# Doubling levels of a triangular inverse in an RWKV-7 mixer: two products and a transposition in place of three products

## The chip, the cores and the metric

The kernel runs on one core of one Trainium2 chip. The metric is the device time of one execution of the whole program in microseconds; a median of several executions is given, lower is better. One execution was taken by the hardware profiler, and all rows below come from it.

## What is computed

The reference is one step of a decoder layer for 512 prompt tokens and 8 decode tokens: a SwiGLU block, a mixing block, an output projection, a second SwiGLU block, with a layer norm after each. The mixing block has two parts side by side: differential attention (4 heads, for the decode tokens over 2048 cached positions) and an RWKV-7 recurrence over 8 heads of width 64:

```python
def step(S, inp):
    r_t, w_t, k_t, v_t, kk_t, b_t = inp
    sa = jnp.einsum('bhvk,bhk->bhv', S, -kk_t)
    S = (S * w_t[:, :, None, :] + sa[..., None] * b_t[:, :, None, :]
         + v_t[..., None] * k_t[:, :, None, :])
    return S, jnp.einsum('bhvk,bhk->bhv', S, r_t)
```

The kernel works the recurrence in 8 chunks of 64 tokens. In each chunk the part that runs token by token becomes a linear system with a unit lower triangular 64x64 matrix, 1 + T, so 8 heads x 8 chunks = 64 inverses of 64x64 are needed. T, the inverse and all products are in float32.

## The kernel before

**Trunk.** The two SwiGLU blocks, the input and the output projection stream weights through two raw buffers and multiply in three terms; this fills the time before about 635 us and after about 1040 us of the profiled span, and the change doesn't touch it.

**The mixing block** lies between. Heads go in pairs i = 0..3 (two heads on the 128 partitions), pairs in two phases: first (0, 1), then (2, 3). A phase has the stages opening, levels, solve, chain. In every stage each engine runs an instruction list of its own, written out by hand in the order in which it is to run (`*_tensor` for TensorE, `*_scalar`, `*_vector`, `*_pool`), and they meet by semaphores alone. TensorE's products go to a ring of four PSUM banks (`ring_order`): each job names its reader (ScalarE "s" or VectorE "v") and takes one bank or an aligned pair, and waits until the jobs that held its banks are read. `was_taken` waits for a job's reader, `take` for TensorE.

**Opening.** T and its transpose are made for both pairs and masked as VectorE takes them out (`masked_out`); the features are turned (`turned`, names tokA to tokV). In the second phase VectorE also finishes the output of the first phase's pairs (`finish_vector`, with a long reciprocal), from the jobs "gate" 0 and 1, which are the last ring jobs ahead of the first level.

**Levels.** The inverse P is built by doubling: five levels l = 0..4 for blocks of 2 to 32. GpSimd masks T for each level into EE (`opening_pool`, `level_pool`). TensorE multiplies Y = EE·P, ScalarE copies Y out, then Z = PT·Y and its transpose ZT = Y·PT, and VectorE subtracts them from P and from the transposed inverse PT. The last level makes ZT alone. Each product is `local`: 16 blocks of 64x64 (2 matmul records each, 32 in all) in one bank, left half and right half of the partitions by turns, so two of the four 64x64 quarters of the array are used.

Between the products of a level stand other things in every list: a tick of the prompt's attention (`attention_tensor`, two ticks to a level, numbered 0 to 11; from a tick's logits VectorE takes a maximum, ScalarE the exponential, VectorE scales, and the next tick transposes the result, line 1091), one or two groups of cached pages (`decode`; a group is four 256 KB loads into one of two buffers, asked for by SyncE once the group before the last is used), and in the first phase the features of the next two pairs: `exponents_vector` at the ends of levels 0 and 3, `keys_vector` at level 1, `features_vector` at level 2, with products "decay", "rate" and "keys" that ScalarE takes.

**Solve and chain.** UV, W and U are `local` products with the inverse; BW, RW, D and out follow (`gather`, which uses all four quarters, as `spread` does in the opening), then the states chunk by chunk.

## Time and profile before

| | us |
|---|---|
| median of 3 runs | 1560.46 |
| lowest, highest | 1551.54, 1562.74 |
| the profiled execution, its own time | 1551.59 |
| its span | 1549.8 |
| TensorE busy in the span | 1354.3 (87%) |
| VectorE, ScalarE, GpSimd busy | 591.4, 416.0, 112.3 |

The span runs from the first to the last instruction of the program; its own time has 1.8 us more around it. TensorE's busy share is high over the whole program because of the trunk; the mixing block has to be read by itself.

### The profile page before, as it was taken

What the parts mean: (1) busy time and instruction counts of PE and PEld (TensorE: products, weight loads), DVE (VectorE), ACT (ScalarE), POOL (GpSimd) and SP (SyncE); (2) the same over time, 40 slices, a digit from 0 to 9 for tenths busy, and PEclk for the clock granted to TensorE, in tenths of its full rate; (3) what the DMA queues carried; (4) which work ended last, traced back from release to release, by engine and by line L of the source; (5) the groups of instructions that cost most, each with busy time, mean ns of one, the idle gap of its engine ahead of it and who ended that gap; (6) DMA issues with size and microseconds to landing.
All of it is one profiled execution on the core that took longest, in us unless ns stands there. A gap on an engine that the chain in (4) does not pass through costs nothing.

```text
span 1549.8 us, 30839 instructions
## 1 busy us (share of the span) xinstructions
PE 1354.3 (87%) x12980; PEld 1207.1 (78%) x12980; DVE 591.4 (38%) x819; ACT 416.0 (27%) x619; POOL 112.3 (7%) x102
## 2 busy tenths in 40 slices
PE   7999999999799879788877888666889999999995
PEld 7999999999689758545455444346779999999995
DVE  4233232322456522334635423274553333322224
ACT  4222222112345311142312212032232322221123
POOL 0000000000000110212202221000200000000000
PEclk9999999999899989979878888887999999999998
DMA  5222221323243336635444476614312222213221
GB/s 192 107 83 81 108 81 41 109 75 101 109 145 117 111 107 198 187 100 152 129 138 139 137 205 190 186 63 165 109 34 104 81 97 92 81 48 102 77 73 55
DMA packets 55966, 174.70 MB, mean 113 GB/s; under 512 B 7105, under 2 KB 7362, under 8 KB 47298
## 3 DMA queue, kind: packets, MB, share of 16 engines
q1 hardware_dynamic: 53282, 168.88, 33.1%
q10 hardware_dynamic: 2592, 4.52, 0.8%
q8 instruction: 67, 1.10, 0.3%
q14 instruction: 25, 0.20, 0.0%
HBM read 163.61 MB, written 9.76 MB: 112 GB/s over the span
## 4 chain that ended last, share of the span: by engine, by line
PE 75%; DVE 10%; DMA 4%; SPq 4%; issue 3%; ACT 3%; POOL 0%; DVEq 0%; ACTq 0%
PE acc L269 60%; PE acc L1173 3%; SPq L1778 2%; PE acc L959 2%; SPq L1780 2%; DMA cache_pages<-in_cache_v 2%; PE acc L1022 2%; PE acc L362 1%; PE acc L1108 1%; DVE weights_lo L252 1%; PE acc L673 1%; DMA cache_pages<-in_cache_k 1%; DMA x_lo<-trunk_lo 1%; DVE scratch L1742 1%; PE acc L1111 1%
## 5 line engine op out<-in xcount | busy, mean ns | idle before, releaser
L252 DVE TENSOR_TENSOR weights_lo<-weights_raw,weights_hi 128x1024 fp32r<-128x1024 f32 (+2 forms) x186 | 207.1, 1123 | 521.1 <-ACT weights_hi L245 521.0
L269 PE MATMUL acc<-x_hi,weights_hi 128*128 128x260 f32 x1824 | 374.3, 287 | 27.6 <-DVE x_lo L422 15.3
L269 PE MATMUL acc<-x_hi,weights_lo 128*128 128x260 f32 x1824 | 370.0, 285 | 0.0
L269 PE MATMUL acc<-x_lo,weights_hi 128*128 128x260 f32 x1824 | 369.7, 284 | 0.0
L245 ACT ACTIVATE weights_hi<-weights_raw 128x1024 fp32r<-128x1024 f32 (+2 forms) x186 | 178.9, 967 | 601.5 <-PE acc L269 584.3
L269 PEld LDWEIGHTS acc<-x_hi,weights_hi 128*128 128x128 f32 x1824 | 284.7, 191 | 39.6 <-issue 35.7
L269 PEld LDWEIGHTS acc<-x_hi,weights_lo 128*128 128x128 f32 x1824 | 283.9, 190 | 0.0
L269 PEld LDWEIGHTS acc<-x_lo,weights_hi 128*128 128x128 f32 x1824 | 283.4, 190 | 0.0
L269 PE MATMUL acc<-hidden_hi,weights_hi 128*128 128x260 f32 x704 | 144.8, 287 | 12.0 <-DVE weights_lo L252 12.0
L269 PE MATMUL acc<-hidden_hi,weights_lo 128*128 128x260 f32 x704 | 144.0, 286 | 0.0
L269 PE MATMUL acc<-hidden_lo,weights_hi 128*128 128x260 f32 x704 | 143.7, 286 | 0.0
L269 PEld LDWEIGHTS acc<-hidden_hi,weights_hi 128*128 128x128 f32 x704 | 110.8, 192 | 12.9 <-issue 12.9
L269 PEld LDWEIGHTS acc<-hidden_lo,weights_hi 128*128 128x128 f32 x704 | 111.0, 192 | 0.0
L269 PEld LDWEIGHTS acc<-hidden_hi,weights_lo 128*128 128x128 f32 x704 | 110.7, 192 | 0.0
L1022 PE MATMUL acc<-cache_pages,query_columns 128*8 128x512 f32 x256 | 41.3, 731 | 23.6 <-DMA cache_pages<-in_cache_v 23.6
L375 POOL TENSOR_TENSOR scratch<-y_sum 128x520 f32<-128x520 f32 x3 | 4.8, 1589 | 748.6 <-DVE y_sum L321 748.6
L293 ACT ACTIVATE hidden_hi<-scratch 128x520 f32 (+1 forms) x44 | 28.1, 639 | 101.5 <-DVE scratch L304 101.5
L959 PE MATMUL acc<-cache_pages,query_columns 128*32 128x512 f32 x256 | 41.0, 725 | 11.4 <-DMA cache_pages<-in_cache_k 10.0
L307 DVE TENSOR_TENSOR hidden_lo<-scratch,hidden_hi 128x520 f32 (+1 forms) x44 | 30.8, 701 | 38.9 <-ACT hidden_hi L293 38.9
L318 DVE SCALAR_TENSOR_TENSOR y_sum<-x_hi,acc 128x520 f32 (+1 forms) x24 | 16.6, 691 | 74.9 <-PE acc L269 57.9
L269 PE MATMUL acc<-mixed_hi,weights_hi 128*128 128x260 f32 x128 | 28.4, 305 | 18.0 <-DVE mixed_lo L1746 13.5
L304 DVE TENSOR_TENSOR scratch<-scratch,acc 128x520 f32<-128x520 f32 x44 | 30.4, 690 | 32.9 <-PE acc L269 32.9
(260 smaller groups left out, 1350.0 us busy)
## 6 DMA issues: line engine op xcount, KB each, us to landing
cache_pages<-in_cache_k SPq DMA_DIRECT2D x128, 256.0 KB, 3.0
cache_pages<-in_cache_v SPq DMA_DIRECT2D x128, 256.0 KB, 3.0
weights_raw<-in_gate_up_a SPq DMA_DIRECT2D x22, 1024.0 KB, 4.8
weights_raw<-in_gate_up_b SPq DMA_DIRECT2D x22, 1024.0 KB, 4.8
weights_raw<-in_w_in SPq DMA_DIRECT2D x13, 1024.0 KB, 4.8
weights_raw<-in_down_a SPq DMA_DIRECT2D x8, 768.0 KB, 4.2
weights_raw<-in_down_b SPq DMA_DIRECT2D x8, 768.0 KB, 4.2
weights_raw<-in_down_a SPq DMA_DIRECT2D x8, 640.0 KB, 3.9
```

The costliest lines, as they stand in the source:

```text
L245: nc.scalar.activation(WH[pr.slot(k)][:, 0:nk, :], RAW[slot][:, 0:nk, P * (k % 2):P * (k % 2) + P], ACT.Copy).then_inc(split_hi, 1)
L252: nc.vector.tensor_tensor(WL[pr.slot(k)][:, 0:nk, :], RAW[slot][:, 0:nk, P * (k % 2):P * (k % 2) + P], WH[pr.slot(k)][:, 0:nk, :].bitcast( ...
L269: mm = nc.tensor.matmul(acc[s][:, a, 0:HALF], w[slot][:, t, :], x[:, k0 + t, HALF * a:HALF * a + HALF], start=begins and t == tiles[0] and ...
L293: nc.scalar.activation(HH[:, bass.ds(2 * (i - 1) + k - 2, 1), :], SCR[:, k:k + 1, :], ACT.Copy).then_inc(h_hi, 1)
L304: dve.tensor_tensor(halves(SCR[:, k, :]), halves(SCR[:, k - 2, :]), accv(k), ALU.mult).then_inc(hidden, 1)
L307: dve.tensor_tensor(HL[:, bass.ds(c, 1), :], SCR[:, k:k + 1, :], HH[:, bass.ds(c, 1), :].bitcast(f32), ALU.subtract).then_inc(acc_free[k], 1)
L318: nc.vector.scalar_tensor_tensor(out=chunk, in0=xh, scalar=coef, in1=accv(s), op0=ALU.mult, op1=ALU.add).then_inc(acc_free[s], 1)
L959: mm = nc.tensor.matmul(bank(DECODE_BANK)[32 * h:32 * h + 32, :], QZ[:, h, b, :], PG[k % RING_GROUPS][:, :, P * h:P * h + P], start=b == 0 ...
L1022: mm = nc.tensor.matmul(bank(DECODE_BANK)[32 * j:32 * j + 8, :], WZ[:, n, 8 * b:8 * b + 8], PG[k % RING_GROUPS][:, j, :], start=False, sto ...
L1173: mm = nc.tensor.matmul(one(name)[rows, 256 * h + 64 * j:256 * h + 64 * j + 64], lhs[rows, h, cols], rhs[rows, h, cols], start=True, stop= ...
L1778: pid = sp.value_load(TABLE[0:1, at:at + 1], min_val=0, max_val=POOL - 1)
L1780: sp.dma_start(PG[slot][:, n, :], cache[bass.ds(pid, 1), :, :].rearrange("a p n -> (a p) n"))\
```

## The change

- `local` is replaced by `crossed`: the 16 blocks of a product go to two banks, and each block's output lands on the partitions of its chunk's parity, so the four quarters of the array are used by turns, in the order of `spread`. Layouts alternate: what goes in by head comes out by chunk parity, and eviction puts it back (`crossing`, `by_parity`).
- T itself is multiplied, Y = T·P, and the level's mask is applied as Y is taken out. So VectorE takes Y out (with `level_mask`), where ScalarE did; GpSimd's masking (`opening_pool`, `level_pool`, EE) goes.
- ZT goes. Instead P is transposed at each level (`turned`, job "PT", 4 transposes into one bank) and ScalarE copies it to PT; Z is made at all five levels, and a sixth transposition stands in the solve after UV.
- In TensorE's list the two transpositions of a level stand right behind the two Y, ahead of the attention tick; by the ring, both use banks of the first Y and wait until VectorE has taken it. In VectorE's list the two evictions of Y stand at the head of a level, ahead of the tick's maximum.
- UV, W and U become crossed products with two banks; tokA is turned by `turned_crossed`, 8 matmuls against the identity for 4 transposes.

```diff
@@ ring_order
                 for l in range(N_LEVELS):
                     for i in two:
-                        add(("Y", l, i), "s")
+                        add(("Y", l, i), "v", 2)
+                    for i in two:
+                        add(("PT", l, i), "s")
...
                     for i in two:
-                        if l < N_LEVELS - 1:
-                            add(("Z", l, i), "v")
-                        add(("ZT", l, i), "v")
+                        add(("Z", l, i), "v", 2)
...
                 for i in two:
-                    add(("UV", i), "s")
+                    add(("UV", i), "s", 2)
+                for i in two:
+                    add(("PT", N_LEVELS, i), "s")
@@
-        def local(pe, name, lhs, rhs):
+        def crossed(pe, name, lhs, rhs):
 
             ring_free(pe, name)
-            for h in range(2):
-                for j in range(4):
-                    for p in range(2):
-                        rows, cols = slice(64 * p, 64 * p + 64), slice(64 * j, 64 * j + 64)
-                        mm = nc.tensor.matmul(one(name)[rows, 256 * h + 64 * j:256 * h + 64 * j + 64], lhs[rows, h, cols],
-                                              rhs[rows, h, cols], start=True, stop=True)
+            for k in range(4):
+                for r, q in ((0, 0), (1, 1), (0, 1), (1, 0)):
+                    rows, cols = slice(64 * r, 64 * r + 64), slice(P * k + 64 * q, P * k + 64 * q + 64)
+                    mm = nc.tensor.matmul(two_banks(name)[64 * q:64 * q + 64, r, 64 * k:64 * k + 64], flat(lhs)[rows, cols],
+                                          flat(rhs)[rows, cols], start=True, stop=True)
             ring_full(mm)
+
+        def crossing(name):
+            return two_banks(name)[:, :, 0:256].rearrange("p q (k n) -> p q k n", n=CH)
@@
+        def turned_crossed(pe, name, src):
+
+            ring_free(pe, name)
+            for j in range(4):
+                for q in range(2):
+                    at = CH * (4 * (j // 2) + 2 * q + j % 2)
+                    mm = nc.tensor.matmul(one(name)[64 * q:64 * q + 64, P * j:P * j + P], src[:, at:at + CH], const(C_ID), start=True,
+                                          stop=True)
+            ring_full(mm)
@@ levels_tensor
                 for i in two:
-                    pe.wait_ge(g("level_masked"), a * N_LEVELS + 2 * l + i - a + 1)
                     if l:
                         was_taken(pe, ("Z", l - 1, i))
                     else:
+                        was_taken(pe, ("TT", i))
                         pe.wait_ge(g("inverse_begun"), i + 1)
-                    local(pe, ("Y", l, i), EE[i % 2], PP[i % 2])
+                    crossed(pe, ("Y", l, i), TT[i % 2], PP[i % 2])
+                for i in two:
+                    turned(pe, ("PT", l, i), flat(PP[i % 2]))
...
                     was_taken(pe, ("Y", l, i))
-                    if l:
-                        was_taken(pe, ("ZT", l - 1, i))
-                    else:
-                        pe.wait_ge(g("turned_begun"), i + 1)
-                    if l < N_LEVELS - 1:
-                        local(pe, ("Z", l, i), PT[u], YY[u])
-                    local(pe, ("ZT", l, i), YY[u], PT[u])
+                    was_taken(pe, ("PT", l, i))
+                    crossed(pe, ("Z", l, i), PT[u], YY[u])
@@ levels_scalar
                 for i in two:
-                    copy_out(act, ("Y", l, i), flat(YY[i % 2]), one(("Y", l, i)))
+                    copy_out(act, ("PT", l, i), flat(PT[i % 2]), one(("PT", l, i)))
@@ phase_pool
-            opening_pool(pool, two)
-            level_pool(pool, two, 1)
             step_begin_pool(pool, a)
-            level_pool(pool, two, 2)
             step_end_pool(pool, a)
@@ levels_vector
             for l in range(N_LEVELS):
+                for i in two:
+                    name = ("Y", l, i)
+                    take(dve, name)
+                    was_read(nc.vector.tensor_tensor(by_parity(flat(YY[i % 2])), crossing(name), level_mask(l), ALU.mult), name)
                 for n, i in enumerate(two):
                     attention_max_vector(dve, 2 * l + n, a, b)
-                    for z, t in (("Z", PP), ("ZT", PT)):
-                        if (z, l, i) in JOB_AT:
-                            take(dve, (z, l, i))
-                            was_read(nc.vector.tensor_tensor(flat(t[i % 2]), flat(t[i % 2]), one((z, l, i)), ALU.subtract), (z, l, i))
+                    name, p = ("Z", l, i), by_parity(flat(PP[i % 2]))
+                    take(dve, name)
+                    was_read(nc.vector.tensor_tensor(p, p, crossing(name), ALU.subtract), name)
                     attention_weights_vector(dve, 2 * l + n, a, b)
```

## Rows read from the trace of the kernel before

**Rows 1.** Windows: us; PE, PEld, DVE, ACT, POOL busy; granted clock, DMA share, GB/s.

```profile
657.00:1011.00 354.00, 279.18 (x4243) 171.05 (x4244) 142.62 (x251) 86.46 (x177) 59.62 (x53) 0.84 0.51 153
```

**Rows 2.** Timeline of PE: start, length, engine, line, records; idle time before. Prices.

```profile
868.00 2.03 PE L1173 MATMUL acc<-inverse,level_e 64*64 64x64 f32 x64
...
778.08 0.69 PE L1185 MATMUL acc<-tokens_b,t_turned 64*64 64x64 f32 x32
778.60 0.65 PE L1185 MATMUL acc<-rb_turned,t_turned 64*64 64x64 f32 x32
...
825.29 0.63 PE L1193 MATMUL acc<-constants,a_features 128*128 128x128 f32 x4 [0.40 <-ACT scratch L1405]
825.76 0.60 PE L1193 MATMUL acc<-constants,b_features 128*128 128x128 f32 x4
```

**Rows 3.** Groups by line, evictions from PSUM: total us, mean ns.

```profile
L1399 ACT ACTIVATE level_y<-acc 128x512 f32<-128x512 f32 x24 | 14.3, 597 | 83.9 <-PE acc L1173 83.9
...
L1591 DVE TENSOR_TENSOR m_turned<-acc,constants 128x512 f32<-128x512 f32 x4 | 2.8, 690 | 14.1 <-PE acc L1162 14.1
```

**Rows 4.** Timeline of PE, first phase, where stages of the levels begin.

```profile
674.03 1.97 PE L1173 MATMUL acc<-level_y,inverse_turned 64*64 64x64 f32 x32
...
691.21 0.90 PE L1091 MATMUL acc<-constants,map 128*128 128x128 f32 x3 [2.22 <-DVE map L1151]
...
701.06 1.18 PE L1173 MATMUL acc<-level_y,inverse_turned 64*64 64x64 f32 x32
...
707.03 0.66 PE L1091 MATMUL acc<-constants,map 128*128 128x128 f32 x4
...
728.64 0.45 PE L666 MATMUL acc<-projected,lora_weights 64*128 64x260 f32 x1 [0.79 <-ACT level_y L1399]
...
743.87 0.38 PE L1091 MATMUL acc<-constants,map 128*128 128x128 f32 x2
...
754.43 0.90 PE L1091 MATMUL acc<-constants,map 128*128 128x128 f32 x3 [5.59 <-DVE map L1151]
```

**Rows 5.** Timeline of DVE, first phase: scaling, exponents, keys, scaling, exponents again.

```profile
680.05 1.37 DVE L1151 SCALAR_TENSOR_TENSOR map<-map,prompt_small 128x256 f32<-128x256 f32 x1
681.35 1.55 DVE L714 TENSOR_TENSOR_SCAN scratch<-constants,scratch 128x64 f32<-128x64 f32 x8
...
683.92 0.69 DVE L722 TENSOR_TENSOR scratch<-scratch 128x512 f32<-128x512 f32 x1
...
706.67 1.19 DVE L731 TENSOR_SCALAR scratch<-scratch 128x520 f32<-128x520 f32 x1
...
712.74 0.69 DVE L735 TENSOR_TENSOR projected<-y_sum,projected 128x520 f32<-128x520 f32 x1
...
741.38 0.48 DVE L1151 SCALAR_TENSOR_TENSOR map<-map,prompt_small 128x256 f32<-128x256 f32 x1
...
743.77 4.04 DVE L714 TENSOR_TENSOR_SCAN scratch<-constants,scratch 128x64 f32<-128x64 f32 x8
...
748.84 0.69 DVE L722 TENSOR_TENSOR scratch<-scratch 128x512 f32<-128x512 f32 x1
```

**Rows 6.** Timeline of ACT, first phase, from the keys' root to the exponential's end.

```profile
681.39 0.60 ACT L1436 ACTIVATE scratch<-acc 128x520 f32<-128x520 f32 x1
...
687.70 0.20 ACT L1133 ACTIVATION_READ_ACCUMULATOR map<-acc,prompt_small 128x1 f32 x1
```

**Rows 7.** Timeline of PE and DVE, opening of the second phase's levels.

```profile
851.16 3.54 PE L1173 MATMUL acc<-inverse,level_e 64*64 64x64 f32 x64 [4.47 <-DVE y_sum L1609]
...
854.63 0.70 PE L1083 MATMUL acc<-constants,projected 128*128 128x128 f32 x4
...
856.84 0.70 DVE L1609 TENSOR_TENSOR y_sum<-group_out,acc 128x520 f32<-128x520 f32 x1
```

**Rows 8.** Timeline of PE, groups of pages with what they waited for.

```profile
650.26 1.07 PE L959 MATMUL acc<-cache_pages,query_columns 128*32 128x512 f32 x8 [0.64 <-DMA cache_pages<-in_cache_k]
...
930.18 1.04 PE L1022 MATMUL acc<-cache_pages,query_columns 128*8 128x512 f32 x8
...
943.35 1.04 PE L1022 MATMUL acc<-cache_pages,query_columns 128*8 128x512 f32 x8 [0.83 <-DMA cache_pages<-in_cache_v]
```

More of the change, by code:

```diff
@@ L148, in layer @@
         mixing = ExitStack()
-        TT, MT, RBT, RKT, PP, PT, YY, EE, TB, TKK, TV = (
+        TT, MT, RBT, RKT, PP, PT, YY, TB, TKK, TV = (
             [sb(f"{n}{u}", [P, 2, 256], f32, mixing)[:, :, :] for u in range(2)]
-            for n in ("t_turned", "m_turned", "rb_turned", "rk_turned", "inverse", "inverse_turned", "level_y", "level_e",
+            for n in ("t_turned", "m_turned", "rb_turned", "rk_turned", "inverse", "inverse_turned", "level_y",
                       "tokens_b", "tokens_k", "tokens_v"))
@@ L562, in ring_order @@
                     for i in two:
-                        add((n, i), "s")
+                        add((n, i), "s", 2)
                 for i in two:
@@ L654, in masked, with level_mask @@
             return const(c, CH).unsqueeze(1).unsqueeze(1).broadcast_to([P, 2, 4, CH])
+        def level_mask(l):
+            return masked(C_LEV + CH * l)
         LW, AG, KN, CUM, DD, E1 = (SCR[:, n, :] for n in range(6))
@@ L1264, in opening_tensor @@
                 was_shifted(pe, 20 + i)
-                for n, src in (("tokA", FA[u]), ("tokB", FB[u]), ("tokK", FK[u]), ("tokV", pj(20 + i))):
-                    turned(pe, (n, i), src)
+                for n, src in (("tokA", FA[u]), ("tokB", FB[u]), ("tokK", FK[u]), ("tokV", pj(20 + i)[:, 0:SEQ])):
+                    (turned_crossed if n == "tokA" else turned)(pe, (n, i), src)
             decode(pe, 2)
@@ L1322, in solve_tensor @@
                 was_taken(pe, ("tokV", i))
-                local(pe, ("UV", i), MT[i % 2], TV[i % 2])
+                crossed(pe, ("UV", i), MT[i % 2], TV[i % 2])
+            for i in two:
+                was_taken(pe, ("Z", N_LEVELS - 1, i))
+                turned(pe, ("PT", N_LEVELS, i), flat(PP[i % 2]))
             step_tensor(pe, b, 0)
@@ L1328, in solve_tensor @@
             for i in two:
-                was_taken(pe, ("ZT", N_LEVELS - 1, i))
+                was_taken(pe, ("PT", N_LEVELS, i))
                 was_taken(pe, ("tokA", i))
-                local(pe, ("W", i), PT[i % 2], token_a(i))
+                crossed(pe, ("W", i), PT[i % 2], token_a(i))
             for i in two:
                 was_taken(pe, ("UV", i))
-                local(pe, ("U", i), PT[i % 2], YY[i % 2])
+                crossed(pe, ("U", i), PT[i % 2], YY[i % 2])
             attention_tensor(pe, 11, a, b)
@@ L1445, in solve_scalar @@
             for i in two:
-                copy_out(act, ("UV", i), flat(YY[i % 2]), one(("UV", i)), -1.0)
+                copy_out(act, ("UV", i), by_parity(flat(YY[i % 2])), crossing(("UV", i)), -1.0)
+            for i in two:
+                copy_out(act, ("PT", N_LEVELS, i), flat(PT[i % 2]), one(("PT", N_LEVELS, i)))
             attention_scalar(act, 10, a, b)
             for i in two:
-                copy_out(act, ("W", i), flat(TT[i % 2]), one(("W", i)))
+                copy_out(act, ("W", i), by_parity(flat(TT[i % 2])), crossing(("W", i)))
             for i in two:
-                copy_out(act, ("U", i), flat(MT[i % 2]), one(("U", i)))
+                copy_out(act, ("U", i), by_parity(flat(MT[i % 2])), crossing(("U", i)))
             attention_scalar(act, 11, a, b)
@@ L1493, in last_scalar @@
             act.wait_ge(g("states_out"), 4 * 32)
-        def opening_pool(pool, two):
-            for i in two:
-                u = i % 2
-                was_taken(pool, ("TT", i))
-                pool.tensor_tensor(heads(EE[u]), heads(TT[u]), masked(C_LEV + CH), ALU.mult).then_inc(g("level_masked"), 1)
-                pool_then(pool, pool.tensor_tensor(heads(PT[u]), heads(TT[u]), masked(C_LEV), ALU.mult))
-                pool.tensor_tensor(heads(PT[u]), masked(C_UNIT), heads(PT[u]), ALU.subtract).then_inc(g("turned_begun"), 1)
-        def level_pool(pool, two, l):
-            for i in two:
-                full(pool, ("Y", l - 1, i))
-                pool.tensor_tensor(heads(EE[i % 2]), heads(TT[i % 2]), masked(C_LEV + CH * (l + 1)), ALU.mult)\
-                    .then_inc(g("level_masked"), 1)
         def by_request(t):
@@ L1553, in phase_pool @@
                 features_pool(pool, nxt[0])
-            level_pool(pool, two, 3)
-            level_pool(pool, two, 4)
             step_begin_pool(pool, b)
@@ L1627, in levels_vector @@
             for l in range(N_LEVELS):
+                for i in two:
+                    name = ("Y", l, i)
+                    take(dve, name)
+                    was_read(nc.vector.tensor_tensor(by_parity(flat(YY[i % 2])), crossing(name), level_mask(l), ALU.mult), name)
                 for n, i in enumerate(two):
                     attention_max_vector(dve, 2 * l + n, a, b)
[L1630 to L1633 removed]
+                    name, p = ("Z", l, i), by_parity(flat(PP[i % 2]))
+                    take(dve, name)
+                    was_read(nc.vector.tensor_tensor(p, p, crossing(name), ALU.subtract), name)
                     attention_weights_vector(dve, 2 * l + n, a, b)
@@ L1960, in constants @@
            v < u, v <= u, (v % 2 == 1) & (u == v - 1), u == v]
-    for n in LEVELS:
-        out.append(((u // n) % 2 == 1) & (v // n == u // n - 1))
+    for n in LEVELS[1:]:
+        out.append(((v // n) % 2 == 1) & (u // n == v // n - 1))
     keep = np.broadcast_to(np.arange(CH) != 0, (P, CH))
```

2 lines of the change are left out of this document (1 added, 1 removed).

## The prediction

> **What bounds the kernel now.** I read the page first. TensorE is busy 87% of the span, but that is mostly the trunk, which the change leaves alone; so I asked for the window of the mixing block's levels, solve and chain. There TensorE is busy 279 of 354 us at a mean granted clock of 0.84, VectorE 143, ScalarE 86 [rows 1]. A clock of 0.84 between levels of 1.2 and 2.4 GHz says that about a third of the window, 113 us, ran at the lower one. Then the chain of waits in that window: it goes through TensorE for the most part, but turns aside to VectorE, to ScalarE and to loads of cached pages again and again. TensorE has 75 us of idle time, and since its list is in order, each piece of it is a wait on the path. Last I went along the timelines of all engines and asked at each stage of the levels what TensorE waited for:
>
> - First phase: attention ticks wait for VectorE's scaling of the maps (the rows at 691.21 and 754.43 say so, with 2.2 and 5.6 us of idle time); at 707.03 and 743.87, by contrast, TensorE goes on with a tick while VectorE is still in its keys and exponents [rows 4, 5]. The reader is to see that TensorE runs ahead of VectorE's long blocks there.
> - Second phase: no features are made, and pages set the pace: groups are used as they land [rows 8].
>
> **Prices.** A `local` product: 64 records of two products take 2.03 us, 1.0 each. Products that use all four quarters: one starts 0.52 after the other (778.08, 778.60). Four transpositions: 0.47 (825.29, 825.76) [rows 2]. Taking a product out of two banks against a mask: 0.69 on VectorE; a copy out on ScalarE: 0.60 [rows 3].
>
> **What goes.** Each phase had 10 Y, 8 Z, 10 ZT and 6 UV, W, U: 34 x 1.0 = 34 us. It gets 26 crossed products x 0.52 = 13.5 and 12 x 0.47 = 5.6: 14.9 us less, 29.8 in both phases. `turned_crossed` has no row: 16 records of 128 columns on two tiles are twice the column time of a crossed product's 32 of 64 on four, so I estimate 1.04; bounds 0.47 (as the transpositions) and 2.1 (no overlap). Four of them add 2.3 (0 to 6.5). TensorE's own work falls by 27 us at full clock. VectorE's count of evictions hardly changes: 18 subtractions per phase become 10 maskings and 10 subtractions. ScalarE goes from 10 to 12 copies. GpSimd's masks go, and with them what they did to VectorE: the same scaling instruction took 1.37 at 680.05, beside a mask, and 0.48 at 741.38 [rows 5], 0.9 less on each of two scalings.
>
> **What comes.** The two transpositions stand ahead of the attention tick and wait, by their banks, until VectorE has masked Y out. So TensorE now waits at the head of every level for whatever VectorE still has in its list, and behind that stand attention, pages and Z. In the trace of before ScalarE took Y out, and TensorE didn't wait for it there. I went through the places where it matters, first phase, from TensorE's starts [rows 4]:
>
> - Opening, level 0: a longer tokA is mostly covered by a wait for a page group (650.26, 0.64 us idle [rows 8]), +0.3 (0 to +2.5). "rate" waits for ScalarE's copies of PT, +0.3; the Z of pair 0 saves nothing, as the next tick waits for ScalarE's gates anyway. **+0.6.**
> - Level 0 to attention 3 (674.03 to 691.21, 17.2 us). Shorter by a product and a subtraction and without the mask beside it, VectorE reaches its exponents at about 677.0 instead of 681.35. They last 3.3 (681.35 to 684.61 [rows 5]), then Y's eviction 0.7, two transpositions 0.9, the keys' product 1.1 and gaps: attention 2 at 683.3, not 681.5. ScalarE's keys, decays and exponential took 6.5 (681.39 to 687.90 [rows 6]), of which 1.3 was a wait for the exponents, so 5.2 now; with the scaling, 1.5, attention 3 begins at 690.1. **-1.1.**
> - Level 1 to 3 (701.06 to 728.64). VectorE reaches its keys about 2.2 earlier, 704.5, is in them 6.8 (706.67 to 713.43 [rows 5]), then 0.7 and 0.9: attention 4 at 713.1 instead of 707.03, +6.1. After that two pairs save 1.5 each and a wait for GpSimd's mask goes; but the page group behind next can be asked for only after this tick's, and lands some 7 us later (estimate, from the 12.1 us that two take between 931.2 and 943.35 [rows 8]), and `features_vector` stands ahead of the next Y. I get 730.1. **+1.5** (-2 to +4).
> - Level 3 to attention 9 (728.64 to 754.43). Two pairs less a product and a subtraction bring VectorE to its exponents 4.1 earlier, 739.7; 5.8 there (743.77 to 749.53 [rows 5]), then 0.7, 0.9, 1.1: attention 8 at 748.5, not 743.87. ScalarE and the scaling from there 6.9: 755.4. **+1.0** (-1 to +4).
> - Solve, to BW (754.43 to 778.08 [rows 2, 4]): seven products of 1.0 become seven of 0.52 and two transpositions, 2.4 less; half of it goes to a page group. **-1.2** (-2.4 to 0).
>
> Sum of the first phase: **+0.8.** Second phase:
>
> - At its first level the second Y now takes two banks and waits for gate 1, where before both Y waited for gate 0 alone. Gate 1 is read by VectorE at the end of a finish with a long reciprocal, 857.54 (some 0.9 earlier without the mask beside it); before, TensorE began at 851.16 and was in attention 0 at 854.63 [rows 7]. Then 0.7, 0.9 and gaps: attention 0 at about 858.6. **+4.0** (+3 to +5).
> - From there pages pace it. From the end of a group's use (930.18 + 1.04) to the use of the group that its buffer allows after it (943.35) pass 12.1 us that the change doesn't touch [rows 8]; between them stand products that are 1.5 shorter per pair, with a subtraction less. Five levels give back up to 8; the step from level 3 to 4 takes some 1.5 of it (`step_out_vector` is ahead of Y there). Taken along the groups, I end about where it was. **-3.5** (0 to -8).
>
> **Clock.** TensorE does less in the same time, so it stands more, and what a stretch of standing is followed by in this trace is a lower clock (the 3.54 us at 851.16 for two products, after 4.5 idle, against 2.03 at 868.00 [rows 2, 7]). Most such stretches lie beside waits; **+2** (0 to +18, below).
>
> Sum: 0.8 + 4.0 - 3.5 + 2 = +3.3. The profiled execution took 1551.59 (span 1549.8 and 1.8 around it), 8.9 under the median of the three runs shown, 1560.46; I apply the difference to the median: **1564.** 1% of it, 15.6 us, is about what a measurement of this kernel can tell from no change; the runs shown lie 11 us apart.
>
> The Trainium skill has a rule against such a change: in "TensorEngine Tiling (Array Packing)", PSUM Bottleneck, it says that tiling speeds up TensorE but not the evacuation of PSUM. The rows agree in that a crossed product is shorter than its eviction, 0.52 against 0.69. By the rule alone the sum would be about 0, by TensorE's own work alone -27.
>
> **Rivals.**
> 1. *TensorE sets the pace after all.* VectorE gets to Y earlier than my walk says and the products' time comes off: 27 us in full, 1533, or the first phase's half with the pages holding the second, -13, 1547. For it: TensorE is busy for 79% of the window. Against it: 707.03 and 743.87, where VectorE's blocks end 6 us after TensorE went on. 8% for all, 12% for half.
> 2. *The clock takes it back and more (slower).* The window had 75 us of idle time and 113 us at the lower level, 1.5 for one. If the removed 30 us become idle time at that rate, 45 us more run at half speed; TensorE is busy for 79% of them and loses half: 18 us, in all +20, 1580. It decides once the clock of the window falls under about 0.78. For it: 851.16. Against it: longer work there hides beside waits for VectorE and pages. 17%.
> 3. *The quarters don't work side by side* in a crossed product, so that it stays at 1.0. Two phases then save 16 products of 1.0 less 24 x 0.47: 5 us instead of 30; with the waits above, +20 or more. The same order of quarters runs at 0.52 in rows 2. 3%.
>
> **How the numbers follow.** Forecast as above, 60%: its own bounds make it 1556 to 1574. Chances of faster by over 1%: the full rival 1 and a little of its half, 0.11; slower: rivals 2 and 3, less those that stay under 1%, and the top of the forecast, 0.18; within 1%: 0.71. The range leaves out full rival 1 and the top of 2 and 3: 1546 to 1581.
>
> **What would show it.** Crossed products 0.52 apart and Y's evictions near 0.69 show the prices. TensorE waiting for VectorE's Y eviction ahead of attention 4, attention 8 and attention 0 of the second phase, for about 6, 5 and 4 us, shows the new wait; none there, and the first rival holds. TensorE's busy time in the block down by 25 to 35 us with its idle time up by as much is the forecast. I would be wrong if VectorE's long blocks came after Y's eviction, or if pages landed sooner as TensorE asks sooner.

## The result, and the profile after

The changed kernel took a median of 1576.1 us (1568.0 to 1582.7, 4 runs), the kernel before beside it 1559.7 (1551.5 to 1562.7, 4 runs); ratio 1.011, 95% interval 1.0075 to 1.0144. 1564 was forecast, with a range of 1546 to 1581: the time lies inside, 12 us over the forecast. The profiled execution took 1576.59 (span 1574.8), near its median. That of before was the fastest of its runs, so the spans differ by 25.0 us where the medians differ by 16.4.

The window of the levels, solve and chain, as in [rows 1], with its end moved by 26 us; the columns are those of that group:

```profile
657.00:1037.00 380.00, 270.09 (x3858) 151.51 (x3851) 137.75 (x255) 87.78 (x181) 27.18 (x28) 0.79 0.49 142
```

TensorE has fewer matmul records (3858 for 4243), but is busy only 9.1 us less, and its idle time rose from 75 to 110 us. The granted clock, the share of TensorE's full clock that the window got, fell from 0.84 to 0.79: more of the products ran at the lower of the two levels. A cleaner measure goes from one instruction to another, from the first "decay" (level 0 of the first phase) to BW of the second: there TensorE is busy 243.6 us for 254.8 before, 11 less, and idle 94.1 for 62.2, 32 more. Then the groups by line that answer to [rows 3], for the same window with an end 3 us later (total us, mean ns, then idle time of the engine before them), and the prices on TensorE's timeline that answer to [rows 2]:

```profile
L1200 PE MATMUL acc<-constants,inverse 128*128 128x128 f32 x96 | 16.6, 329 | 21.3 <-DVE level_y L1633 21.3
...
L1638 DVE TENSOR_TENSOR inverse<-inverse,acc 128x512 f32<-128x512 f32 x20 | 13.7, 687 | 71.8 <-PE acc L1177 71.8
L1416 ACT ACTIVATE inverse_turned<-acc 128x512 f32<-128x512 f32 x24 | 13.5, 595 | 102.8 <-PE acc L1200 102.8
...
L1633 DVE TENSOR_TENSOR level_y<-acc,constants 128x512 f32<-128x512 f32 x20 | 13.2, 684 | 3.2 <-PE acc L1177 3.1
```

```profile
844.03 1.09 PE L1209 MATMUL acc<-constants,a_features 128*64 128x128 f32 x16 [0.40 <-ACT scratch L1422]
845.06 0.66 PE L1200 MATMUL acc<-constants,b_features 128*128 128x128 f32 x4
...
891.42 0.69 PE L1177 MATMUL acc<-level_y,inverse_turned 64*64 64x64 f32 x32
891.94 0.65 PE L1177 MATMUL acc<-inverse,t_turned 64*64 64x64 f32 x32
```

The prices are as forecast: crossed products start 0.52 apart, `turned_crossed` takes 1.03 to the next start, Y's eviction 0.68 on VectorE, the copy of the transposed inverse 0.60. What the reader should see is the first group's last column: the transpositions (L1200) have 21.3 us of TensorE's idle time ahead of them, all ended by VectorE's eviction of Y (L1633), and that eviction itself was hardly ever kept waiting (3.2 us in 20). VectorE was busy with something else. TensorE's timeline at the places where it waits longest, with the attention tick behind the first:

```profile
683.63 1.97 PE L1200 MATMUL acc<-constants,inverse 128*128 128x128 f32 x8 [3.98 <-DVE level_y L1633]
685.39 1.94 PE L678 MATMUL acc<-scratch,constants 128*128 128x260 f32 x4
687.13 0.63 PE L1096 MATMUL acc<-constants,map 128*128 128x128 f32 x2
687.69 1.65 PE L1113 MATMUL acc<-projected 64*128 64x384 f32 x2
689.27 0.79 PE L1116 MATMUL acc<-late_constants,constants 128*128 128x128 f32 x2
...
718.78 1.97 PE L1200 MATMUL acc<-constants,inverse 128*128 128x128 f32 x8 [6.62 <-DVE level_y L1633]
720.55 1.06 PE L1096 MATMUL acc<-constants,map 128*128 128x128 f32 x4
...
764.67 1.97 PE L1200 MATMUL acc<-constants,inverse 128*128 128x128 f32 x8 [6.88 <-DVE level_y L1633]
...
870.21 0.96 PE L1177 MATMUL acc<-inverse,t_turned 64*64 64x64 f32 x32 [4.51 <-DVE y_sum L1611]
875.85 1.13 PE L1177 MATMUL acc<-inverse,t_turned 64*64 64x64 f32 x32 [4.67 <-DVE y_sum L1611]
```

And VectorE's timeline ahead of the second and third of them. It works through its keys and then takes Y, later through its exponents and then takes Y, without a gap:

```profile
711.24 1.18 DVE L736 TENSOR_SCALAR scratch<-scratch 128x520 f32<-128x520 f32 x1
712.46 3.40 DVE L737 RECIPROCAL scratch<-scratch 128x520 f32<-128x520 f32 x1
...
718.04 1.29 DVE L1633 TENSOR_TENSOR level_y<-acc,constants 128x512 f32<-128x512 f32 x2
...
758.25 4.04 DVE L719 TENSOR_TENSOR_SCAN scratch<-constants,scratch 128x64 f32<-128x64 f32 x8
...
763.93 1.28 DVE L1633 TENSOR_TENSOR level_y<-acc,constants 128x512 f32<-128x512 f32 x2
```

Starts on TensorE's timeline, us; the last four columns are kernels of the next section:

| | before | after | before_three_waits | filler_in_waits | blocks_behind_y | blocks_and_gates |
|---|---|---|---|---|---|---|
| "decay" and "rate", level 0 | 659.97 | 661.56 | 661.14 | 662.65 | 661.01 | 660.84 |
| attention 2 | 681.48 | 687.13 | 684.29 | 686.54 | 681.63 | 681.45 |
| attention 4 | 707.03 | 720.55 | 718.74 | 717.14 | 704.14 | 703.96 |
| attention 8 | 743.87 | 768.12 | 765.31 | 762.39 | 738.90 | 738.58 |
| BW | 778.08 | 798.28 | 798.94 | 792.07 | 771.41 | 770.62 |
| attention 1, phase 2 | 861.81 | 885.29 | 881.49 | 876.84 | 856.00 | 848.08 |
| BW, phase 2 | 976.96 | 999.20 | 999.96 | 994.10 | 969.60 | 959.01 |

The first row shows by how much the profiles differ already when the levels begin. 20 of the 25 us are there at the first BW; attention 0 of the second phase begins at 878.67 for 854.63 [rows 7], 24 later; from there to the end it stays about so.

### The profile page after: what moved, and what is told of

Read it like the earlier page. It is cut to its first block, busy times and chain, and to the rows that moved or that the text cites. A ratio compares the mean times of both kernels' runs of the same rounds, so it can differ in the third digit from the quotient of the medians.

```text
span 1574.8 us, 30093 instructions
## 1 busy us (share of the span) xinstructions
PE 1346.2 (85%) x12612; PEld 1189.0 (75%) x12612; DVE 585.9 (37%) x823; ACT 417.2 (26%) x623; POOL 75.0 (5%) x74
## 3 DMA queue, kind: packets, MB, share of 16 engines
q8 instruction: 64, 1.05, 0.3%
## 4 chain that ended last, share of the span: by engine, by line
PE 35%; DVE 8%; SPq 3%; DMA 3%; issue 2%; ACT 2%; DVEq 0%; ACTq 0%
PE acc L269 26%; SPq L1783 2%; PE acc L1027 2%; DMA cache_pages<-in_cache_v 2%; SPq L1785 1%; PE acc L1113 1%; PE acc L362 1%; DMA x_lo<-trunk_lo 1%; DVE scratch L1604 1%; DVE scratch L1747 1%; DVE weights_lo L252 1%; PE acc L1177 1%; PE acc L678 1%; PE acc L1116 1%; PE acc L1200 1%
## 5 line engine op out<-in xcount | busy, mean ns | idle before, releaser
L1145 DVE TENSOR_REDUCE prompt_small<-acc 128x2 f32<-128x256 f32 (+3 forms) x16 | 13.2, 824 | 75.3 <-PE acc L1116 75.3
```

## The experiments

Theory: the change puts VectorE's list ahead of TensorE's tick. What is in that list ahead of Y's eviction makes TensorE stand (wait without work), and it then works at the lower clock. There are three rivals: the crossed products and transpositions make the loop of a level longer, whoever waits; the removed work turns into standing whatever the order, and the clock takes it back; the loads of cached pages set the time.

All ratios are to the kernel before, timed beside it; 1% is 15.6 us.

| kernel | median us | ratio | 95% interval |
|---|---|---|---|
| before_three_waits | 1576.9 | 1.0144 | 1.0102 to 1.0186 |
| blocks_behind_y | 1548.2 | 0.9958 | 0.9930 to 0.9987 |
| blocks_and_gates | 1535.6 | 0.9893 | 0.9849 to 0.9936 |
| after_gates | 1561.0 | 1.0043 | 1.0022 to 1.0064 |
| before_gates | 1548.5 | 0.9966 | 0.9945 to 0.9987 |
| y_on_scalar | 1556.4 | 1.0008 | 0.9983 to 1.0032 |
| products_twice | 1559.2 | 1.0040 | 1.0021 to 1.0059 |
| filler_in_waits | 1567.1 | 1.0082 | 1.0052 to 1.0112 |
| before_one_wait | 1563.9 | 1.0084 | 1.0056 to 1.0113 |
| before_wait_filled | 1561.6 | 1.0058 | 1.0040 to 1.0077 |
| before_filler | 1542.2 | 0.9933 | 0.9907 to 0.9959 |
| filler_at_ticks | 1528.2 | 0.9830 | 0.9800 to 0.9860 |

**The waits alone, in the kernel before** (before_three_waits; on VectorE only the semaphores for them are added).

```diff
                 for n, i in enumerate(two):
+                    if nxt and not n and l in (1, 4):
+                        pe.wait_ge(g("exponents"), nxt[l // 4] + 1)
+                    if nxt and not n and l == 2:
+                        pe.wait_ge(g("keys_set"), 1)
                     attention_tensor(pe, 2 * l + n, a, b)
```

> The kernel before with three waits alone added to TensorE's list and no other change of it: attention 2 and 8 of the first phase wait for VectorE's exponents, attention 4 for its keys. By the trace of before these tick starts move from 681.5 to about 684.6, from 707.0 to 713.4 and from 743.9 to 749.5. Theory (the waits, and the lower clock behind them, are the loss): 10 to 20 us slower than before, 1570 to 1580, nearest 1574, with the ticks behind the waits at the lower clock. Rival (what VectorE delays is made up at the next wait for a page or a scaled map, and the loss lies in the crossed products and transpositions): within 4 us of before, 1556 to 1564.

TensorE's timeline at the three ticks:

```profile
684.29 0.69 PE L1096 MATMUL acc<-constants,map 128*128 128x128 f32 x2 [4.16 <-DVE scratch L722]
...
718.74 1.12 PE L1096 MATMUL acc<-constants,map 128*128 128x128 f32 x4 [6.38 <-DVE projected L735]
...
765.31 0.69 PE L1096 MATMUL acc<-constants,map 128*128 128x128 f32 x2 [5.55 <-DVE scratch L722]
```

The ratio is 1.0144, and its first phase ends 20.9 us late, as that of the changed kernel does (20.2); 1.2 and 1.6 of this were there at "decay" already. The three waits alone, without any of the change's products, are enough for a loss like the first phase's, and nothing further along makes them up.

**The waits taken out of the changed kernel** (blocks_behind_y): `exponents_vector`, `keys_vector`, `features_vector` and `bonus_terms_vector` move from the end of a level to behind the next level's two evictions of Y; and in blocks_and_gates the second phase's opening as well.

```diff
@@ levels_vector, behind the evictions of Y
+                if l == 4:
+                    bonus_terms_vector(dve, a)
+                if nxt and l in (1, 4):
+                    exponents_vector(dve, nxt[l // 4])
+                if nxt and l == 2:
+                    keys_vector(dve, nxt[0])
+                if nxt and l == 3:
+                    features_vector(dve, nxt[0])
@@ blocks_and_gates: finish_vector moved from opening_vector to level 2 and the solve; opening_scalar
+            for i in before:
+                copy_out(act, ("gate", i), halves(Y[:, 4 + i, :]), wide(("gate", i)))
```

> The changed kernel with VectorE's list reordered: exponents, keys, features and bonus terms of a level stand behind the next level's two evictions of Y instead of ahead of them. Nothing else differs. Theory (VectorE's list holds the transpositions, and with them the attention ticks, back): TensorE no longer waits 4.0, 6.6 and 6.9 us ahead of attention 2, 4 and 8 of the first phase, the stage 701 to 728 loses its 7 us and the stage 728 to 754 its 8 us, and the time falls by 14 to 22 us to about 1557. Rival (the loop of a level itself is longer, with VectorE on both sides of it and a copy between): the waits move to Z and to the scaled maps, and the time stays at 1572 to 1580. Rival (the removed TensorE work becomes standing anyhow and the clock takes the rest): the three waits go, but the window's granted clock stays near 0.80, and the time is 1568 to 1574.

> As blocks_behind_y, and in the second phase's opening ScalarE copies the two gates of the first phase's pairs out of their banks, so that VectorE's finish of these pairs isn't ahead of the first level's Y any more: the first finish stands behind Y's evictions of level 2, the second in the solve. Theory: the 4.5 and 4.7 us of TensorE's waits for the finish go, attention 0 of the second phase begins some 8 us sooner after the opening, and 4 to 8 us of it reach the end: 4 to 8 us under blocks_behind_y, about 1551. Rival (pages pace the second phase and take any gain of its opening back): within 2 us of blocks_behind_y.

TensorE's timeline of blocks_behind_y at the same places:

```profile
679.83 1.09 PE L1200 MATMUL acc<-constants,inverse 128*128 128x128 f32 x8 [1.05 <-DVE level_y L1633]
...
681.63 0.38 PE L1096 MATMUL acc<-constants,map 128*128 128x128 f32 x2
...
703.21 1.09 PE L1200 MATMUL acc<-constants,inverse 128*128 128x128 f32 x8
704.14 0.60 PE L1096 MATMUL acc<-constants,map 128*128 128x128 f32 x4
...
737.09 1.09 PE L1200 MATMUL acc<-constants,inverse 128*128 128x128 f32 x8 [0.53 <-DVE level_y L1633]
...
738.90 0.38 PE L1096 MATMUL acc<-constants,map 128*128 128x128 f32 x2
```

The waits are 1.05, none and 0.53, and the transpositions take 0.9 where they took 1.8. The ratio is 0.9958: the reorder is worth 1.5% of the kernel, 24 us, a little over the upper end of what was expected. From the first "decay" to the first BW TensorE is busy 86.4 us and idle 24.0, at a granted clock of 0.85; in the changed kernel it is 98.7 and 38.0 at 0.73, in the kernel before 98.0 and 20.1 at 0.86. So of the 26 us that the reorder takes off this stretch about half is standing, and half is products that no longer run at the lower level. Moving the gates gives 0.65% more, over the upper end too. blocks_and_gates beats both kernels, and refutes the first two rivals for the main loss: it has the same products and leaves out the same work, and takes 34 us less. Pages don't take it back either: blocks_behind_y is 26.9 us ahead of the changed kernel at the first BW and 28.5 at the end of the span.

**The gates alone, on both kernels** (after_gates, before_gates).

> The changed kernel with the gates alone moved: ScalarE copies the first phase's gates out, VectorE's two finishes stand behind level 2's Y and in the solve of the second phase; the blocks of the first phase stay ahead of Y. Theory (two separate waits add): the first phase stays at its +20, the second gives what it gave between blocks_behind_y and blocks_and_gates, 7 to 12 us: 1564 to 1569, ratio to before 1.003 to 1.007. Rival (pages give the opening's gain back when the first phase is late): within 3 us of the changed kernel, ratio 1.009 to 1.013.

> The kernel before with the gates alone moved in the same way, the first finish at the end of level 1, the second in the solve. It tells how much of blocks_and_gates is the change's own. In the kernel before, TensorE waits 4.5 us for the first finish at 851.16. Theory (the wait for the finish was there before and goes in the same way): 3 to 8 us faster than before, ratio 0.995 to 0.998, so that the change with both orders mended is some 0.5% better than before with the gates moved. Rival (the second phase's pages hold the kernel before as well): within 2 us of before.

Both ratios came as the theory said. 1.011 less 1.0043 is 0.67%, and 0.9958 less 0.9893 was 0.65%: the two mended waits add. In the kernel before the same move gives 0.34%. So with both lists mended the change is worth 0.9966 less 0.9893, 0.7%, 11 us.

**Y back on ScalarE** (y_on_scalar): GpSimd's `level_pool` returns for all five levels, `crossed(pe, ("Y", l, i), EE[i % 2], PP[i % 2])`, and

```diff
@@ levels_scalar
+                for i in two:
+                    copy_out(act, ("Y", l, i), by_parity(flat(YY[i % 2])), crossing(("Y", l, i)))
```

> The changed kernel with one part undone: GpSimd masks T for each level again and ScalarE takes Y out of its two banks, as before; VectorE subtracts Z alone. Crossing, the transposed inverse by transposing and the order of the lists stay. Theory (the loss is that VectorE's eviction of Y stands behind its long blocks, ahead of the transpositions): the three waits of the first phase are gone, attention 4 begins near 705, and the time is 0.5 to 1.5% under the kernel before, near blocks_behind_y (0.996) and blocks_and_gates (0.989), since the second phase's Y waits for the gates only by its own banks. Rival (transposing ahead of the tick is itself the cost, whoever takes Y out): TensorE waits for ScalarE's copies of Y instead, behind its roots and exponentials, and the time stays at or over the kernel before. GpSimd's masks cost VectorE up to 0.9 us for a scaling beside them again.

The ratio is 1.0008: one percent comes back. Attention 4 begins at 706.56 without a wait, and the other two waits are gone as well, so who takes Y out matters and not the transposition ahead of the tick. But 0.5 to 1.5% under the kernel before had been expected, and the time is the one that the rival named, though not for the rival's reason. What still holds it, as far as TensorE's timeline shows:

```profile
723.97 1.13 PE L1177 MATMUL acc<-inverse,level_e 64*64 64x64 f32 x32 [4.22 <-POOL level_e L1526]
...
849.57 0.69 PE L1177 MATMUL acc<-inverse,level_e 64*64 64x64 f32 x32 [4.47 <-DVE y_sum L1627]
855.21 1.08 PE L1177 MATMUL acc<-inverse,level_e 64*64 64x64 f32 x29 [4.94 <-DVE y_sum L1627]
```

GpSimd's mask for level 3 is late, as it was in the kernel before (4.19 us there), and the second pair's Y, with two banks, waits for the second finish. blocks_behind_y, which doesn't move the gates either, is 0.5% faster, with intervals that just overlap: masking at the eviction looks like a gain once VectorE's list is in order, but no run isolates it.

**TensorE's work given back** (products_twice), on blocks_and_gates.

```diff
@@ crossed
-            for k in range(4):
+            for k in (0, 1, 2, 3) * 2:
```

> blocks_and_gates with every crossed product issued twice into the same banks (the second pass writes the same values): 26 more products of 0.52 us in each phase, 27 us of TensorE's own work at full clock, as much as the change takes away. It tells what the removed work is worth once VectorE's list is in order. blocks_and_gates stands 0.7% under before_gates, 11 us. Theory (about half of the product time lies beside waits for maps and pages, the rest on the path): 8 to 16 us slower than blocks_and_gates, ratio to before 0.994 to 1.000. Rival (TensorE's work sets the pace of the levels): all 27 us come, ratio 1.005 to 1.009. Other rival (it is hidden anyway, and keeps the clock up): within 3 us, ratio 0.987 to 0.992.

The ratio is 1.0040 for 0.9893: 23 us for 27 us of work, more than the theory said and near the rival that TensorE sets the pace. The BW products of the two phases on its timeline:

```profile
782.18 0.69 PE L1192 MATMUL acc<-tokens_b,t_turned 64*64 64x64 f32 x32
...
980.73 0.69 PE L1192 MATMUL acc<-tokens_b,t_turned 64*64 64x64 f32 x32
```

The first is 11.6 us later than in blocks_and_gates, the second 21.7. With VectorE's list in order, TensorE's work is on the path for the most part.

**The clock.** filler_in_waits puts products nobody reads into the changed kernel's three waits; before_one_wait and before_wait_filled do one wait without and with them.

```diff
@@ filler_in_waits, ahead of the transpositions; FILL = (0, 3, 5, 0, 5)
+                if nxt and l in (1, 2, 4):
+                    pe.wait_ge(g("at_copied"), (1, 3, 0, 5)[l - 1])
+                    for n in range(FILL[l]):
+                        nc.tensor.matmul(bank(TURN_BANK), const(C_ID), PROJ[:, 8 + a, 0:SEQ], start=True, stop=True)
@@ before_one_wait, on before, ahead of the attention tick; wait for at_copied and loop only in before_wait_filled
+                    if nxt and not n and l == 2:
+                        pe.wait_ge(g("at_copied"), 3)
+                        for _ in range(6):
+                            nc.tensor.matmul(bank(TURN_BANK), const(C_ID), PROJ[:, 8 + a, 0:SEQ], start=True, stop=True)
+                        pe.wait_ge(g("keys_set"), 1)
```

> The changed kernel with 3, 5 and 5 products of 512 columns in float32, whose result nobody reads, put in TensorE's list ahead of the transpositions of levels 1, 2 and 4 of the first phase, that is into the three waits of 4.0, 6.6 and 6.9 us. The waits stay; TensorE only doesn't stand during them. Theory (part of the loss is the lower clock after a wait): attention 2 and 4 last 3.1 and 2.3 us again instead of 5.2 and 3.9, the transpositions 0.9 each instead of 2.0, and the time falls by 5 to 10 us to about 1569. Rival (the lower clock hides beside other waits): within 2 us of the changed kernel, 1574 to 1578; if the fillers outlast the waits it gets slower by the rest.

> The kernel before with one of the three waits alone: attention 4 of the first phase waits for VectorE's keys, 6.4 us of standing at 713. Theory (a wait at the head of a tick is passed on in full, since the tick's logits begin the next chain over ScalarE and VectorE, and the lower clock behind it takes the rest): 6 to 10 us slower than before, ratio 1.004 to 1.0065, about a third of before_three_waits. Rival (the prediction's walk: most of the 6 us is made up at the next page or mask that TensorE would have waited for): 0 to 3 us, ratio 1.000 to 1.002.

> before_one_wait with six products of 512 columns in float32 that nobody reads in TensorE's list just ahead of the added wait, so that TensorE stands about 1 us there instead of 6.4. The wait for VectorE's keys is the same. In before_one_wait attention 4 began 5.9 us later than in the kernel before, the first phase's BW 10.1 us later, and the whole was 1.0084 of before. Theory (the delay itself is 6 us, the rest is the lower clock behind it): attention 4 again some 6 us later, BW only 5.5 to 7 us later, tick and page at the higher clock, ratio 1.004 to 1.006. Rival (the 4 us come from a chain over VectorE, ScalarE or pages that the late tick starts, whatever the clock): BW 9 to 11 us later again, ratio 1.007 to 1.010.

TensorE's timeline of filler_in_waits at attention 2, to be laid beside the rows at 683.63 to 689.27 above:

```profile
680.76 2.84 PE L1312 MATMUL acc<-projected,constants 128*128 128x512 f32 x6
684.73 1.09 PE L1201 MATMUL acc<-constants,inverse 128*128 128x128 f32 x8 [1.13 <-DVE level_y L1638]
685.66 1.04 PE L679 MATMUL acc<-scratch,constants 128*128 128x260 f32 x4
686.54 0.38 PE L1097 MATMUL acc<-constants,map 128*128 128x128 f32 x2
686.85 0.91 PE L1114 MATMUL acc<-projected 64*128 64x384 f32 x2
687.69 0.49 PE L1117 MATMUL acc<-late_constants,constants 128*128 128x128 f32 x2
```

The same instructions take 0.91 for 1.65, 0.49 for 0.79: the higher of the two levels (1.2 and 2.4 GHz). From level 0's "decay" to BW this kernel needs 129.4 us at a granted clock of 0.82, the changed one 136.7 at 0.73, the kernel before 118.1 at 0.86: between these profiles 7.3 us of the first phase's loss go with the clock behind the three waits. The medians point the same way, 1.0082 for 1.011, some 4 us, but their intervals overlap; the size is not settled.

One wait, before_one_wait, then before_wait_filled:

```profile
712.89 1.11 PE L1096 MATMUL acc<-constants,map 128*128 128x128 f32 x4 [6.38 <-DVE projected L735]
713.94 0.79 PE L1113 MATMUL acc<-projected 64*128 64x128 f32 x2
...
716.83 1.94 PE L964 MATMUL acc<-cache_pages,query_columns 128*32 128x512 f32 x8
718.70 1.97 PE L1178 MATMUL acc<-level_y,inverse_turned 64*64 64x64 f32 x32
...
744.50 0.33 PE L1096 MATMUL acc<-constants,map 128*128 128x128 f32 x1
```

```profile
709.36 0.66 PE L1096 MATMUL acc<-constants,map 128*128 128x128 f32 x4 [1.03 <-DVE projected L735]
709.95 0.48 PE L1113 MATMUL acc<-projected 64*128 64x128 f32 x2
...
711.61 1.94 PE L964 MATMUL acc<-cache_pages,query_columns 128*32 128x512 f32 x8
...
738.50 0.30 PE L1096 MATMUL acc<-constants,map 128*128 128x128 f32 x1 [0.34 <-issue]
```

The single wait costs 1.0084, some 13 us (9 to 18 by the interval), where 6 to 10 were expected; at BW the kernel is 10.1 late. Attention 4 to 7 lasts 27.5 us in the kernel before, 31.6 behind the wait, 29.1 behind the filled wait: of 4.1 us that the wait adds behind itself, the filler takes 2.5 back. From the first "decay" to BW the granted clock is 0.81 behind the wait, and 0.86 with the filled wait as in the kernel before; by these, some 48, 34 and 33 us ran at the lower level. The filled kernel came at 1.0058, as the theory said, with an interval that overlaps that of the unfilled one, but its attention 4 began only 2.3 us later than before's and not 6, and its BW 4.3; the last section says why, and why single profiles don't settle such a difference.

**Fillers where the waits stay** (filler_at_ticks on blocks_and_gates, before_filler on before_gates): the same products ahead of attention 1, 3 and 9, 17 and 14 in all.

```diff
@@ levels_tensor; FILL = {0: {1: 4, 3: 3, 9: 5}, 2: {1: 1, 3: 2, 9: 2}}, in before_filler {1: 2, 3: 2, 9: 5} first
+                    if 2 * l + n in FILL[a]:
...
+                        for _ in range(FILL[a][2 * l + n]):
+                            nc.tensor.matmul(bank(TURN_BANK), const(C_ID), PROJ[:, 8 + a, 0:SEQ], start=True, stop=True)
                     attention_tensor(pe, 2 * l + n, a, b)
```

> blocks_and_gates with products of 512 columns in float32 that nobody reads put ahead of attention 1, 3 and 9 of both phases, where TensorE stands 4.1, 3.6 and 4.9 us in the first phase and 1.8, 2.3 and 2.3 in the second for the scaled maps: 4, 3, 5 and 1, 2, 2 products. Theory (standing is followed by the lower clock, wherever it comes from): the granted clock of the levels rises, the stretches behind these waits are shorter by 1 to 3 us each in the first phase, and the time falls by 3 to 8 us, ratio to before 0.983 to 0.987. Rival (behind these waits the lower clock hides beside the next wait): within 2 us of blocks_and_gates, ratio 0.988 to 0.991; where fillers outlast the wait it is slower.

> before_gates with fillers of 512 columns in float32 that nobody reads ahead of attention 1, 3 and 9, where it stands 2.7, 2.2 and 5.6 us in the first phase and 1.8, 2.2 and 2.2 in the second: 2, 2, 5 and 1, 2, 2 products. It tells whether the gain of filler_at_ticks (0.6% against blocks_and_gates) belongs to the changed kernel or to any kernel with such waits. Theory (standing is followed by the lower clock in both): 4 to 9 us faster than before_gates, ratio to before 0.991 to 0.994. Rival (longer products here keep the clock up by themselves): within 2 us of before_gates, ratio 0.995 to 0.998.

The ratios are 0.9830 for 0.9893 and 0.9933 for 0.9966: both as the theory said and both the same way, but the intervals of each pair overlap. The windows of their levels to chain, blocks_and_gates first, then filler_at_ticks:

```profile
656.00:996.00 340.00, 260.41 (x3861) 144.46 (x3862) 137.98 (x256) 88.27 (x183) 27.86 (x28) 0.82 0.53 159
```

```profile
658.00:988.00 330.00, 258.61 (x3862) 146.29 (x3864) 137.47 (x255) 88.08 (x183) 28.30 (x28) 0.87 0.54 163
```

TensorE is busy no longer, fillers included, at a clock of 0.87 for 0.82. filler_at_ticks has the lowest median here, 1.7% under the kernel before.

## Why the prediction was right and wrong

**The number.** It lies inside the range partly by luck: 1576 is over the bounds that the forecast gave itself, 1556 to 1574, and in the room that was left for the second rival; and the sum of +3.3 stands against +25 between the profiles and +16 between the medians.

**Right: prices and places.** The prices held, `turned_crossed` to 0.01 us. The new wait stands at attention 4, attention 8 and the second phase's opening, 6.6, 6.9 and 4.7 us for "about 6, 5 and 4" (4.0 at attention 2, which the walk had only as a later start), and VectorE's contention with GpSimd is gone (the scaling at 679.29 takes 0.48). The Trainium skill says in "TensorEngine Tiling (Array Packing)", PSUM Bottleneck, that tiling speeds up TensorE but not PSUM's evacuation. The trace agrees in that TensorE now waits for evictions, but the eviction's own 0.68 us isn't what costs. What costs is the place of the eviction in VectorE's list, which the rule doesn't name, and with that place mended the change is a gain.

**Wrong: the sum's terms.** Profile against profile:

| stage | forecast | measured |
|---|---|---|
| opening and level 0 | +0.6 | +2.6 |
| level 0 to attention 3 | -1.1 | +3.7 |
| attention 3 to level 1's Z | 0 | -0.3 |
| level 1 to 3 | +1.5 | +6.9 |
| level 3 to attention 9 | +1.0 | +8.0 |
| attention 9 to BW | -1.2 | -0.7 |
| to attention 0 of phase 2 | +4.0 | +3.8 (-1.2 up to the products of the gates, +5.1 behind them) |
| from there on | -3.5 | +1.0 |
| clock, in no stage | +2 | in the rows above |

- *The clock term was mis-sized, and it is the largest miss.* +2 was taken, because low stretches "lie beside waits". The ones here lie behind waits, in ticks and products on the path. By the prediction's own sign TensorE's busy time was to fall by 25 to 35 us and its idle time to rise by as much. From the first "decay" to the second BW the idle time rose by 32, but the busy time fell by 11 only: some 16 of the 27 us that were removed came back as products at the lower level, at a granted clock of 0.80 for 0.85.
- *What was to be made up further on was mis-sized.* After the late attention 4 the walk gave back 4.6 us by shorter pairs and a mask; before_one_wait shows a wait passed on in full, and in the changed kernel the stretch from attention 4 to level 3 is 21.0 us for 21.6. Of the 4 us that are missing the clock seems to take 3: filler_in_waits needs 17.9.
- *At level 3 savings were counted that aren't on the path.* VectorE was to reach its exponents 11.1 us after "decay" (728.64 to 739.7); it took 16.7 (741.54 to 758.25). From "decay" to attention 7 pass 5.86 us before and 5.85 after: the tick waits there for ScalarE's gates, just as the prediction says of level 0, so that pair's saving is nothing. Behind it the tick and its page take 5.8 us for 3.3, at the lower level, which is most of the rest.
- *Pages gave nothing back* in the second phase: the -3.5, walked along the groups, measured +1.0.

**The rivals.** The first, that TensorE sets the pace, was put down at 20% on the ground that at 707.03 and 743.87 TensorE goes on while VectorE is still in its blocks. That is evidence for it: an engine that needn't wait is the one whose work counts, as products_twice shows (23 of 27 us). What the walk missed is that the change itself takes this freedom away. So the sum is two large terms and not many small ones: about 34 us from two places in VectorE's list (1.011 to 0.9893), against a gain of which 11 us remain beside the mended kernel before.

The second rival, that the clock takes the work back, is nearer to what the changed kernel did than the forecast. It had 30 us more idle time, 45 more at the lower level and 18 of longer products, in all +20; the profiles have 32, some 40 and 16. The two differ mainly in the price of the clock. What the rival had wrong is that removed work must turn into standing: blocks_and_gates leaves out the same work, and TensorE idles there 64.0 us for 62.2 before, at 0.83 for 0.85. So the standing, and most of the clock's fall, comes with the waits in VectorE's list and not with the removed work.

Open is where the other 12 or so of the 23 us that the removed products are worth have gone. products_twice, with the work given back, takes 8.5 us more than before_gates from the first "decay" to the second BW, and 6.7 of that is standing; the extra turn over ScalarE's copy in each level is a candidate that no run isolates.

## What to carry to other kernels

When an eviction moves from one engine to another, read the new engine's list ahead of it at each place, and move its long blocks that nobody waits for behind it: here that order was worth three times the change. Price a new wait on TensorE at more than its length where a chain begins behind it (6.4 us of standing cost some 13 here), and count the lower clock behind it into the price. And where TensorE runs ahead of the others, take that as a sign that its work is on the path, and ask what in the change will end its lead.

## What was not expected of the hardware

- Work that nobody reads seems to make kernels faster: with 17 products of 0.9 us or more in places where TensorE stood anyway, the granted clock of the window rose from 0.82 to 0.87 and the ratio fell by 0.63%; with 14 of them on before_gates the clock rose from 0.83 to 0.89 and the ratio fell by 0.33%. The clocks are clear, the times less so, since their intervals overlap. The Trainium skill, in "TensorE: Matmul & The Clock Gate", section HAM oscillation, tells of waits that drop TensorE's clock in a real kernel; these runs agree, and their granted clocks show that filling the wait brings part of it back.
- Where the lower level falls differs between executions of the same list. From attention 3 to 4 the kernel before took 15.8 us [rows 4] behind a wait of 2.22, before_gates, whose list is the same up to there, 11.2 behind 2.23; TensorE's timeline of before_gates:

```profile
690.52 0.55 PE L1091 MATMUL acc<-constants,map 128*128 128x128 f32 x3 [2.23 <-DVE map L1151]
...
701.73 0.66 PE L1091 MATMUL acc<-constants,map 128*128 128x128 f32 x4
```

  The same transposition takes 0.90 in the one and 0.55 in the other. A stage of one profile can thus be off by 4 to 5 us, which is why before_wait_filled's early attention 4 says nothing of its wait.
